# Delta rule blocks of 64 by 64: lower half of the partitions by TensorE's transpose, upper half by a product with the identity

### Which function is being tuned?

```python
def _gated_delta_chunked(q, k, v, g, beta):
    ...
    kk = jnp.einsum("nbhid,nbhjd->nbhij", kc, kc)
    lower = jnp.where(strict, bc[..., :, None] * kk * decay, 0.0)
    rhs = jnp.concatenate([vc * bc[..., None], kc * (bc * jnp.exp(gc))[..., None]], axis=-1)
    sol = lax.linalg.triangular_solve(lower + jnp.eye(CHUNK, dtype=lower.dtype), rhs,
                                      left_side=True, lower=True, unit_diagonal=True)
    u, w = sol[..., :DV], sol[..., DV:]
    qk = jnp.einsum("nbhid,nbhjd->nbhij", qc, kc) * decay
    def step(S, xs):
        ...
        v_new = u_i - jnp.einsum("bhck,bhkv->bhcv", w_i, S)
        o = (jnp.einsum("bhck,bhkv->bhcv", q_i * jnp.exp(g_i)[..., None], S)
             + jnp.einsum("bhij,bhjv->bhiv", qk_i, v_new))
        ...
```

### What does the change do?

The blocks on partitions 0 to 63 go through `pe.transpose` with the 64 by 64 corner of the identity; those on partitions 64 to 127 stay a product with `identc`. The order of the blocks and the semaphore increment, which is on the last upper block, stay the same.

```diff
                 def small_turns(dst, lo, src):
                     for t in range(TPG):
                         for half in HALVES:
-                            mm = pe.matmul(ps[half, dst, lo + t * CHUNK:lo + (t + 1) * CHUNK], src[half, t, :], identc[half, :],
-                                           start=True, stop=True)
+                            cols = slice(lo + t * CHUNK, lo + (t + 1) * CHUNK)
+                            if half.start == 0:
+                                pe.transpose(ps[half, dst, cols], src[half, t, :], ident[half, half])
+                            else:
+                                mm = pe.matmul(ps[half, dst, cols], src[half, t, :], identc[half, :], start=True, stop=True)
                     return mm
```

### What does the profiler show before the change?

One profiled execution on the slowest core, in us unless ns is written; L12 is line 12 of the kernel. 1 busy time (PEld: TensorE's weight loads), 2 busy tenths in 40 slices (PEclk: granted clock), 3 DMA queues, 4 the chain that ended last, 5 costly groups with the idle time before them and its releaser, 6 DMA issues. The chain is left out here.

```text
span 2542.7 us, 39214 instructions
## 1 busy us (share of the span) xinstructions
PE 2366.6 (93%) x15048; PEld 1812.9 (71%) x15048; DVE 1505.7 (59%) x1785; ACT 1159.1 (46%) x1296; POOL 438.1 (17%) x396
## 2 busy tenths in 40 slices
PE   5999998899998999998994999999999999999994
PEld 3777887777776777733453888888888888888883
DVE  5556202555443333312116888888888888888884
ACT  4232222222222333321113776777677677777772
POOL 6100202232321000012231011111110111111101
PEclk9999998999997999999995999999999999999997
DMA  7446521001002222064215999999999999999994
GB/s 275 154 145 183 156 78 43 19 19 35 19 31 71 67 88 75 34 232 166 115 66 178 371 373 374 376 374 376 374 370 373 378 379 382 380 375 373 376 362 149
DMA packets 266048, 556.95 MB, mean 219 GB/s; under 512 B 13256, under 2 KB 66605, under 8 KB 262861
## 3 DMA queue, kind: packets, MB, share of 16 engines
q1 hardware_dynamic: 256717, 530.15, 57.9%
q0 software_dynamic: 4608, 16.78, 2.6%
q10 hardware_dynamic: 4608, 8.39, 0.9%
HBM read 511.21 MB, written 44.07 MB: 218 GB/s over the span
## 5 line engine op out<-in xcount | busy, mean ns | idle before, releaser
L2417 PE MATMUL ps<-whigh,xeT 128*128 128x512 f32 x2048 | 667.0, 399 | 1.5 <-DVE xeT L2564 1.5
L2572 DVE TENSOR_TENSOR wlow<-hT,whigh 128x2048 fp32r<-128x2048 f32 x192 | 431.8, 2283 | 74.5 <-ACT whigh L2513 74.5
L2417 PEld LDWEIGHTS ps<-whigh,xeT 128*128 128x128 f32 x2048 | 386.0, 188 | 90.9 <-issue 1.9
L2417 PE MATMUL ps<-wlow,xeT 128*128 128x512 f32 x1024 | 405.3, 396 | 0.0
L2513 ACT ACTIVATE whigh<-hT 128x2048 fp32r<-128x2048 f32 x192 | 358.5, 1910 | 16.8 <-PE ps L2417 16.8
L2417 PE MATMUL ps<-whigh,hidT 128*128 128x512 f32 x1024 | 333.6, 396 | 1.5 <-DVE hidT L2601 1.5
L2572 DVE TENSOR_TENSOR wlow<-oaT,whigh 128x2048 fp32r<-128x2048 f32 x96 | 216.7, 2285 | 48.9 <-ACT whigh L2513 48.9
L2572 DVE TENSOR_TENSOR wlow<-obT,whigh 128x2048 fp32r<-128x2048 f32 x96 | 217.8, 2283 | 28.5 <-ACT whigh L2513 28.5
L2417 PEld LDWEIGHTS ps<-whigh,hidT 128*128 128x128 f32 x1024 | 192.3, 188 | 47.4 <-issue 1.7
L2417 PEld LDWEIGHTS ps<-wlow,xeT 128*128 128x128 f32 x1024 | 193.3, 189 | 43.5
L2417 PE MATMUL ps<-wlow,hidT 128*128 128x512 f32 x512 | 202.2, 395 | 0.0
(11 more groups left out here) (291 smaller groups left out, 3419.6 us busy)
## 6 DMA issues: line engine op xcount, KB each, us to landing
hT<-in_w_down SPq DMA_DIRECT2D x66, 1024.0 KB, 9.6
obT<-in_w_up SPq DMA_DIRECT2D x64, 1024.0 KB, 9.6
hT<-in_w_up SPq DMA_DIRECT2D x64, 1024.0 KB, 7.4
hT<-in_w_gate SPq DMA_DIRECT2D x62, 1024.0 KB, 10.1
oaT<-in_w_down SPq DMA_DIRECT2D x62, 1024.0 KB, 7.2
oaT<-in_w_gate SPq DMA_DIRECT2D x34, 1024.0 KB, 10.0
obT<-in_w_gate SPq DMA_DIRECT2D x32, 1024.0 KB, 7.1
oaT<-in_w_ada SPq DMA_DIRECT2D x20, 1024.0 KB, 7.9
```

The lines of the kernel that those rows point to most:

```text
L2417: mm = pe.matmul(out, lhs[x], rhs[y], start=start and i == 0, stop=stop and i == 2)
L2572: dve.tensor_tensor(wlow[slot][:, :], raw[(FIRST + x) % RAW_SLOTS], whigh[slot][:, :].bitcast(F32), ALU.subtract).then_inc(low_done, 1)
```

### How long did it take before?

| | before |
|---|---|
| time, median of 3 | 2543.75 us |
| profiled execution | 2544.42 us, span 2542.7 us |
| TensorE matmul busy | 2366.6 us (93%) |
| VectorE, ScalarE, GpSimd busy | 1505.7, 1159.1, 438.1 us |
| mean granted TensorE clock | 0.963 of full speed |
| line 1186 (`small_turns`) | 414 to 753 us of the span |

### Did it help?

Slower: a run takes 7.3% more time than it did.

The kernel after takes 2730.44 us (median) against 2543.28 us: 187 us more. The ratio is 1.0727, 95% interval [1.0706, 1.0748]. One of the four executions after fell in a slower state (3606.49 us at a mean clock of 0.633), and the ratio leaves it out.

The account below looks back on a forecast made before the run. The prediction took TensorE to bound the delta rule. Lost overlap of 58 ns in each of 384 pairs, about 22 us, less what waits absorb, gave plus 18 us: 2562 us, range 2536 to 2600 us.

Parts of the forecast that it names:

- TensorE sets the pace there: In the delta rule TensorE is busy 36 to 37 of every 40 us, so its work per block counts almost in full.
- a pair falls from four records to three: In `small_turns`, 384 pairs: two records per product, one per transpose; 11 us at most saved if records were the limit.
- the upper half's two records set the pair: In `small_turns`, if the transpose still overlaps with the upper product, a pair stays at 117 ns and nothing is won.
- a transpose takes 55 to 60 ns: For the lower blocks in `small_turns`: 64 columns at nearly 1 ns each, from about 124 ns for 128 columns.
- The pair needs three slots of some 58 ns in a row: 58 ns more: In `small_turns`, if the transpose's mode stops overlap with the upper product: 58 ns more, times 384, about 22 us.
- The price of a change: From small products to a full transpose, 0.59 us instead of 0.47; paid at every alternation, up to 40 us more.

### Why was the prediction wrong?

The forecast was slower by 18 us (2562 us, range 2536 to 2600); the kernel became slower by 187 us. The direction was right, the size wrong by a factor of ten.

**The main cause.** On TensorE a float32 transpose of 64 by 64 doesn't run beside a product, and each change from one to the other leaves 0.15 to 0.17 us between two starts, where products of one half start 0.058 us apart. The change put eight such changes into every call. A pair of blocks took 0.43 us where it had taken 0.117, and from one call to the next in a level it was 2.18 us instead of 0.93. Taken for all 96 calls, this is 1.25 × 96 = 120 us, read at the full clock and with the 32 calls outside the levels priced like those in them. With the same transposes and products, but the four transposes ahead of the products in each call (two changes instead of eight), the loss was 60 us instead of 187. With a one-record bfloat16 product in the transpose's place, in the alternating order, it was gone (2539.4 us against 2544.79). With products alone, grouped by halves in each call, it was 11 us. So it is neither the order nor the number of records but the transpose among products.

**The second loss: the clock.** The mean granted clock fell from 0.963 to 0.928 of full speed. In time at half the clock (1.2 of 2.4 GHz) this is about 188 us before, 2542.7 × 2 × 0.037, and 393 us after, 2728.9 × 2 × 0.072: 205 us more. In the kernel with the transposes grouped, the same stretch of two units took 28.5 us at a clock of 1.00 and 34.4 us at 0.77, 0.37 us for each us at half the clock. An estimate for the change is then 205 × 0.37 = 76 us. Together with the 120 us it is 196, where 187 were measured. By the 0.30 us that the 19 executions of the kernel before give, it is 205 × 0.30 = 62 us, and the sum 182. Two other kernels fit the same sum. Grouped, 96 × 0.48 us and 46 us more at half the clock give 46 + 17 = 63, measured 60. With the change in the levels alone, 64 × 1.25 us and 138 us more at half the clock give 80 + 51 = 131, measured 130. (With 0.30 in place of 0.37 the two sums are 60 and 121.) That the change itself brings the fall of the clock is shown by the kernels together: the time at half the clock is about 180 us with the bfloat16 product or with products grouped, 188 before, 235 with the transposes grouped, 327 with the levels changed alone and 393 with the whole change. The split, 120 us and 62 to 76 us, is an estimate that comes within 10 us in three kernels; no run held the clock up while the array emptied.

**The steps of the prediction, one by one.**

- That TensorE sets the pace there, so that what it does counts almost in full, was right. VectorE's, ScalarE's and GpSimd's busy times stayed within 5 us, and the time followed TensorE.
- That a pair falls from four records to three was right and worthless. With three records and the overlap kept (the bfloat16 product), the median was 5 us lower (ratio 0.9986, interval 0.9973 to 0.9999). This bears out the forecast's reading that the upper half's two records set the pair.
- That a transpose takes 55 to 60 ns was right where it stands among its like. With four in a row they started 0.083, 0.056 and 0.056 us apart. (The 124 ns for a transpose of 128 columns, from which it was worked out, held a part of a change: in the trace the first is 0.165 us ahead of the second, and the others follow at 0.109.)
- "The pair needs three slots of some 58 ns in a row: 58 ns more" is the step that failed. It priced the loss of overlap and took the array to go on at full pace otherwise; the pair cost 0.31 us more, not 0.058. Priced as the forecast did, the lost overlap is 22 us of the 187; with the four lower products of a call ahead of the four upper ones and no transposes at all, where a part of the overlap was kept, the kernel lost 11 us.
- The price of a change was in sight: 0.12 us from small products to a full transpose in the kernel before. It was treated as an extra, counted in one direction, at 40 us (384 times 0.12 is 46), and then left out of the sum. A pair has two changes. Twice 0.12 us and the lost 58 ns make 0.30 us, times 384 is 115 us, close to the 120 that the traces show.
- The clock was not in the sum at all, without a reason. It cost some 62 to 76 us. The levels, where the array emptied most, kept 0.96; the half clock came later in the unit, in the scan.

The Trainium skill, page "TensorEngine Tiling (Array Packing)", section "Restrictions and Gotchas", lists the transpose mode on float32 input as mutually exclusive with column tiling. What the trace shows fits this, without showing the reason: the 64 by 64 float32 transposes ran, 83, 56 and 56 ns from start to start where four stood in a row, but never beside a product on the other half. The page gives no price for it; here it is 0.31 us a pair. The Trainium skill, page "Perfetto Trace Analysis", section "Transposes", advises to use transpose rather than a standard matmul for a logical transposition. For blocks of 64 by 64 that alternate with products the measurement says the opposite, by 187 us.

**What stays open.** Whether it is the transpose's mode that empties the array, or the form in which a float32 transpose uses it. In the kernel before, plain products that change from 64 to 128 partitions of input and back pay 0.15 us a change as well (1.17 us for 16 records that fill 0.87). Why the clock falls when it does: in the change the levels with their transposes ran at 0.96 and the end of the scan, some 25 us later, at 0.50, while with the levels changed alone the low stretches lay irregularly. Nor was it tried whether a 16-bit transpose empties the array as well.

### What carries over to other kernels?

Before an operation of another mode goes into a stream of small overlapping products, count the changes, not the records. A pair with its two changes cost 0.31 us more here, 0.16 us a change, or 0.13 without the 58 ns of lost overlap; the record that was saved is worth 58 ns on its half, and nothing where the other half sets the pace. So keep such operations in runs, though even so this kernel lost 60 us, and keep the products if they already overlap. Changes between products of different shapes belong in the count too (0.15 us each). If a row of the old trace already shows what one change costs (0.12 us here), multiply it by all the changes, in both directions, and put it in the sum rather than beside it. And when TensorE bounds a stretch and the change makes it emptier, allow for a lower granted clock as well, there or behind it; here it added half as much again or more (62 to 76 us to 120).

### What was not expected of the hardware?

- A product on one half of the partitions finds its partner on the other half across the borders of groups: with all lower products of a call ahead of all upper ones, only 11 us (0.46%) were lost, and the trace shows the last upper products of a call among the first lower ones of the next group.
- bfloat16 and float32 products on different halves overlapped as well as two float32 ones: 1.53 us for a stretch that took 1.52 us before.
- Plain products pay for a change of shape what transposes and products pay for theirs: in the kernel before, 0.15 us for each change between blocks on 64 and on 128 partitions of input.
- The clock's longest fall came in the same place of each of the first seven units, at the end of the scan, 20.5 us at 0.50 in each 68.3 us.
